# Every fifth low part of the last projections' weights is made by GpSimd in a float32 transformer layer on eight cores

### What does this kernel compute?

```python
    y_mla = mla_branch(...)      # ends in (o * silu(gate)) @ w_o_mla
    merged = jax.nn.sigmoid(m_mla) * y_mla + jax.nn.sigmoid(m_lru) * y_lru
    x = x + merged @ w_out
    ple_gate = jax.nn.sigmoid(rms_norm(x, ple_norm) @ w_ple_gate)
    x = x + (p @ w_ple) * ple_gate
    return rms_norm(x, final_norm)
```

### Which lines change?

GpSimd makes the low part of every fifth slab, counted from slab 2 of `o_mla` and ending before the last six slabs of `ple_gate`. `N` is the number of slabs. VectorE skips those slabs and counts only its own in `lo_ready`; GpSimd counts in `pool_lo_ready`, and TensorE waits for both counts. VectorE's other work keeps its places in the list.

```diff
+    BY_POOL = set(range(at[("o_mla", 0, 2)], N - 6, 5))
+    low_by_dve = [sum(n not in BY_POOL for n in range(s + 1)) for s in range(N)]
+    low_by_pool = [sum(n in BY_POOL for n in range(s + 1)) for s in range(N)]
...
             pool.memset(qr2[QK_ROPE:].bitcast(F32), 1.0).then_inc(rope_all, 1)
+            for s in sorted(BY_POOL):
+                pool.wait_ge(hi_ready, s + 1)
+                pool.tensor_tensor(low_of(s, 0, widths[s]), loaded(s, 0, widths[s]), high_of(s, 0, widths[s]).bitcast(F32),
+                                   ALU.subtract).then_inc(pool_lo_ready, 1)
...
             def low(s):
 
+                if s in BY_POOL:
+                    return
                 dve.wait_ge(hi_ready, s + 1)
...
-                pe.wait_ge(lo_ready, s + 1)
+                pe.wait_ge(lo_ready, low_by_dve[s])
+                if low_by_pool[s]:
+                    pe.wait_ge(pool_lo_ready, low_by_pool[s])
```

More of the change, by code:

```diff
@@ L306, in trunk_layer @@
         x_landed = [sem(f"x_landed{n}") for n in range(KD // 2)]
-        (hi_ready, lo_ready, slab_used, dve_step, act_step, consts_landed, late_landed, pos_landed, mask_landed, xown_landed,
+        (hi_ready, lo_ready, pool_lo_ready, slab_used, dve_step, act_step, consts_landed, late_landed, pos_landed, mask_landed, xown_landed,
          out_stored, ones_made, x_squared, x_folded, sum_done, var_ready, root_ready, diag_ready, spread_out, h_ready, h_hi, h_lo, sp_asked, sp_exp,
@@ L315, in trunk_layer @@
          norm_ready, fold_copied, folded, ple_copied, ple_folded, sig_done, lru_gated, gate_ready, x2_ready) = map(sem, (
-            "hi_ready lo_ready slab_used dve_step act_step consts_landed late_landed pos_landed mask_landed xown_landed "
+            "hi_ready lo_ready pool_lo_ready slab_used dve_step act_step consts_landed late_landed pos_landed mask_landed xown_landed "
             "out_stored ones_made x_squared x_folded sum_done var_ready root_ready diag_ready spread_out h_ready h_hi h_lo sp_asked sp_exp "
```

### What did one profiled run look like?

One profiled execution on the slowest core, in us unless ns is written; L12 is line 12 of the kernel. 1 busy time (PEld: TensorE's weight loads), 2 busy tenths in 40 slices (PEclk: granted clock), 3 DMA queues, 4 the chain that ended last, 5 costly groups with the idle time before them and its releaser, 6 DMA issues.

```text
span 764.8 us, 7689 instructions; the slowest of 8 cores (758.0 to 764.8 us)
## 1 busy us (share of the span) xinstructions
PE 676.1 (88%) x2956; PEld 539.6 (71%) x2956; DVE 618.9 (81%) x581; ACT 531.2 (69%) x481; POOL 1.4 (0%) x6
## 2 busy tenths in 40 slices
PE   1699999899998999999999996999998879597883
PEld 1487788688876787777788785977877657375562
DVE  4798889786989799677988879359776499999996
ACT  4566896788677886687885775456574469687774
POOL 0000000000000000000000000000000000000000
PEclk9999999999999999999999998599989989789897
DMA  8937587957487784858965968226795998999990
GB/s 249 336 131 246 157 268 230 311 177 242 152 257 242 237 275 148 285 196 273 309 222 182 315 217 300 69 96 220 238 294 195 324 324 284 347 339 346 345 317 27
DMA packets 32229, 185.88 MB, mean 243 GB/s; under 512 B 3840, under 2 KB 6272, under 8 KB 13248
## 3 DMA queue, kind: packets, MB, share of 16 engines
q1 hardware_dynamic: 31824, 184.97, 73.6%
q10 hardware_dynamic: 368, 0.41, 0.2%
HBM read 184.85 MB, written 0.52 MB: 242 GB/s over the span
## 4 chain that ended last, share of the span: by engine, by line
PE 52%; DVE 24%; DMA 12%; ACT 9%; issue 3%; SPq 1%; DVEq 0%; ACTq 0%
PE ps L1187 51%; DVE wlo L756 10%; DMA raw<-in_slab_ple_gate 7%; ACT whi L451 3%; DVE more_lo L756 3%; DMA xraw<-in_xt 2%; DVE xraw L950 1%; DMA raw<-in_slab_m_mla 1%; DVE h L947 1%; DMA raw<-in_slab_g_lru 1%; DMA raw<-in_slab_u 1%; DVE zt L798 1%; SPq L406 1%; DVE ii L838 1%; DVE ptl L920 1%
## 5 line engine op out<-in xcount | busy, mean ns | idle before, releaser
L756 DVE TENSOR_TENSOR wlo<-raw,whi 128x2048 fp32r<-128x2048 f32 (+2 forms) x182 | 335.9, 1890 | 38.1 <-ACT whi L451 32.2
L451 ACT ACTIVATE whi<-raw 128x2048 fp32r<-128x2048 f32 (+2 forms) x182 | 280.6, 1587 | 46.9 <-PE ps L1187 27.8
L1187 PE MATMUL ps<-h,whi 128*128 128x512 f32 x672 | 212.5, 401 | 2.9 <-DVE h L947 2.9
L1187 PEld LDWEIGHTS ps<-h,whi 128*128 128x128 f32 x672 | 127.8, 191 | 35.6 <-issue 5.0
L1187 PE MATMUL ps<-h,wlo 128*128 128x512 f32 x320 | 127.7, 399 | 0.0
L1187 PE MATMUL ps<-whi,h 128*128 128x512 f32 x272 | 79.2, 406 | 8.9 <-DVE wlo L756 8.6
L1187 PE MATMUL ps<-wlo,h 128*128 128x512 f32 x272 | 78.0, 402 | 0.0
L1187 PEld LDWEIGHTS ps<-h,wlo 128*128 128x128 f32 x320 | 60.9, 190 | 14.9
L1187 PEld LDWEIGHTS ps<-whi,h 128*128 128x128 f32 x272 | 50.4, 189 | 26.0 <-DVE wlo L756 14.4
L1187 PEld LDWEIGHTS ps<-wlo,h 128*128 128x128 f32 x272 | 52.1, 191 | 12.7
L756 DVE TENSOR_TENSOR more_lo<-more_raw,whi 128x2048 fp32r<-128x2048 f32 x22 | 49.1, 2287 | 0.4
(11 more groups left out here) (251 smaller groups left out, 974.2 us busy)
## 6 DMA issues: line engine op xcount, KB each, us to landing
raw<-in_slab_u SPq DMA_DIRECT2D x40, 512.0 KB, 9.0
raw<-in_slab_g_lru SPq DMA_DIRECT2D x16, 1024.0 KB, 7.5
raw<-in_slab_m_lru SPq DMA_DIRECT2D x16, 1024.0 KB, 8.0
raw<-in_slab_m_mla SPq DMA_DIRECT2D x16, 1024.0 KB, 7.6
raw<-in_slab_g_mla SPq DMA_DIRECT2D x16, 1024.0 KB, 7.3
raw<-in_slab_o_lru SPq DMA_DIRECT2D x16, 1024.0 KB, 7.9
raw<-in_slab_o_mla SPq DMA_DIRECT2D x9, 1024.0 KB, 8.2
raw<-in_slab_ple_gate SPq DMA_DIRECT2D x9, 1024.0 KB, 25.4
```

What stands on the lines that cost most here:

```text
L451: act.activation(high_of(s, 0, widths[s]), loaded(s, 0, widths[s]), ACT.Copy).then_inc(hi_ready, 1)
L756: dve.tensor_tensor(low_of(s, 0, widths[s]), loaded(s, 0, widths[s]), high_of(s, 0, widths[s]).bitcast(F32), ALU.subtract).then_inc(lo_rea ...
L1187: return pe.matmul(o, l, r, start=start, stop=stop, skip_group_check=True)
```

### How long did it take before?

| | us |
|---|---|
| time before, median of 2 runs (769.33 to 772.89) | 771.11 |
| the profiled execution's own time | 766.62 |
| its span on the slowest core | 764.8 |
| PE busy | 676.1 (88%) |
| DVE busy | 618.9 (81%) |
| ACT busy | 531.2 (69%) |
| POOL busy | 1.4 (0%) |
| HBM read | 184.85 MB, 242 GB/s over the span |

### What was expected?

From about 605 us, DMA transfers and VectorE were taken to bound the kernel together. At most 5 us could be won (766 us), while exclusion would add 3 to 20 us; a mild form gave 774 us, between 763 and 788.

### Did it help?

Slower: a run takes 2.3% more time than it did.

The kernel with the change took 787.41 us (median of 11 runs), the kernel before 768.95 us (median of 10 runs, taken beside it): the ratio is 1.0233, with a 95% interval of 1.0194 to 1.0272. It is 18.5 us slower. The ratio is that of the means without one slow run of each (811.49 us before, and 818.97 us after, where the cores of one die showed a lower granted clock), so it is not the quotient of the two medians.

A forecast was written before the change was run, and what follows sets the result against it.

The forecast's parts named there:

- exclusion: From about 605 us: VectorE and GpSimd keep each other out while both read two SBUF tensors; chance 0.65.
- What the transfers leave to win: From about 605 us: 20.6 us leave VectorE but transfers stay, so at most 5 us is won, giving 766 us.
- the gap in the queue: DMA queue at 620 to 640 us: its unused share, 0.18 x 20 = 3.6 us, can be won.
- GpSimd's latency: GpSimd's longer low part is hidden if it runs beside VectorE, as ScalarE's high parts lie up to five slabs ahead.
- GpSimd's time: One low part on GpSimd: 4 to 6 us, estimated as three streams of a 1.9 us memset of 2048 elements.
- Its price: If the engines exclude each other, 36 to 54 us replace 20.6 on VectorE; after overlap and catching up, plus 3 to 20 us.
- the prediction's fifth for overlap: A fifth of VectorE's added time under mutual blocking may overlap with its work on PSUM.
- the upper ends: Top figures for mutual blocking: 33 us more on VectorE, plus 20 us in time, and 790 us with nothing overlapped.
- the catching up: Last seven slabs: they arrive every 3.1 us and cost VectorE 2.3, so some 5 us is won back.
- The figure of 774: Whole kernel: the likeliest time in us, for a mild form of the engines blocking each other.

### Why was the prediction right in its direction and short in its size?

The prediction said 774 us, within 763 to 788, with a likely exclusion between GpSimd and VectorE; 787.41 us was measured, 18.5 us above the kernel before, at the upper end of the range. It gave a chance of 0.80 to a time within 2% of before and of 0.17 to one slower by over 2%; the ratio was 1.0233, and its interval (1.0194 to 1.0272) reaches to both sides of 2%. The main cause is shown: every subtraction of GpSimd, which reads SBUF for 4.5 us, held one VectorE instruction with two SBUF inputs until it had ended, 33 us over nine slabs, where moving the low parts took only 20 us off VectorE. With GpSimd reading constants beside an unchanged kernel, VectorE was busy 27.2 us more and the time rose by 27.0 us; with memsets of the same length, which read nothing, the time stayed (ratio 0.9974).

- **What the transfers leave to win.** The prediction gave at most 5 us, since the DMA share is 0.8 to 1.0. With the nine low parts taken off VectorE and only zeros written by GpSimd, VectorE was busy 19.2 us less and the ratio was 0.9989: nothing that can be measured. The limit was read rightly; the 3.6 us hoped for from the gap in the queue did not reach the end, though the gap closed (DMA share 0.99 from 620 to 640 us, where it was 0.82, each on the slowest core of its run).
- **GpSimd's latency.** It was said to be hidden, as ScalarE's high parts lie ahead. With three memsets, 5.5 us for a slab, and TensorE waiting for the third, the kernel took 769.16 us, against 770.84 before. In the change itself TensorE waited for GpSimd's low parts 0.2 to 0.9 us on each core. That holds.
- **GpSimd's time.** The estimate of 4 to 6 us, made from a memset, met 4.54 us, the shortest of the nine. The Trainium skill (GPSIMD Engine Reference, Elementwise — side-by-side cycle accounting) gives 4497 ns for an addition of two tensors with 2048 float32 in each partition. The trace agrees for this subtraction of the same size.
- **The exclusion.** It had a chance of 0.65 and is what happened. `ya<-zt,sm_mla`, issued at 665.71 us while GpSimd read until 668.58, ended at 669.13 us, and took 3.42 instead of 0.69 us; `zt<-ps,zt`, with one input in PSUM, ran within the same read at its usual 0.69 us; memsets by GpSimd stretched nothing (2288 ns for each low part, 2287 before). The Trainium skill (SBUF — State Buffer, Who interferes with whom) says that two SBUF inputs contend with a GpSimd instruction that reads SBUF and not with one that only writes, and (Summary: rules for kernel authors) that the second to issue is blocked until the first has finished. On each of these points the trace agrees.
- **Its price.** It was put at plus 3 to 20 us. Of 9 x 4.5 = 41 us of reads, 33 fell on VectorE; the prediction's fifth for overlap (8 us) was about right. VectorE's own excess was 13 us of the 18.5. The arithmetic of the upper ends does not come out: 54 us of reads less 20.6, less a fifth (10.8) and less 5 is 17.6 us and not 20, and with nothing overlapped its 33 us more would have given 804 us and not 790.
- **The step that failed** is the catching up: the last seven slabs, which arrive every 3.1 us and cost VectorE 2.3, were to win back some 5 us. They won nothing. At the end of the norm, before these slabs' low parts, VectorE on core 4 was 18.8 us later than before, counted from the end of attention, and at its last instruction 19.1 us. There was no slack to take: in the kernel before, VectorE waited for high parts 0.2 us over this whole part, so it was not waiting for arrivals in the first place. And the norm's root, the next low part, TensorE's product with it, ScalarE's copy of the sum and its next high part hang on one another: from that low part to the one after the wait it took 9.35 us after and 9.09 before.
- **A term that was left out** is idle time. Where VectorE has a low part less, it does not always get the next input sooner. On core 4 it had 12.9 us more busy time and 6.1 us more idle time than before, most of it (4.9 us) at two places where it made one low part fewer and then waited for the other engines. So the loss there is 33 us of stretches, less 20 us taken off, plus 6 us of the 20 that turned into idle time. The other kernels show the same: with nothing taken off VectorE its idle time stayed (12.0 us for 11.9, medians of the eight cores), with the nine low parts taken off and half as long reads it rose to 18.5 us although the busy time fell, and with them taken off and no reads to 30.0 us. Where 5 us less were expected 6 us more came, which is most of the 13 us between 774 and 787.
- **The figure of 774** was put between the case with the exclusion and the one without, and not in the likelier one. With reads of 4.5 us the prediction's own sum for the exclusion gives 41 - 20.6 - 8 - 5 = 7 us, or some 778 us. That the range reached 787.41 us is owed to its width, as neither the missing catch-up nor the idle time was foreseen.

It stays open how the 6 us of idle time would change with other places for the nine slabs. Filling the low parts early and reading apart gave 777.59 us, but it also cut VectorE's busy time by 8.5 us against the change, so it does not say what the idle time alone costs.

### What carries over to other kernels?

Before elementwise work with SBUF inputs goes from VectorE to GpSimd, ask what VectorE does in that time: if it is mostly two-input work in SBUF, the piece moved can cost VectorE most of GpSimd's time (3.7 of 4.5 us here) in place of its own (2.2 us). And check what else is at its limit: here 19 us less work on VectorE were worth nothing, since the weights arrived no faster, while 27.2 us more work on it cost 27.0 us. Before counting on an engine to catch up, look how long it waited for its inputs before the change; VectorE had waited 0.2 us for its high parts, and caught up nothing.

### What did the runs show of the hardware that was not expected?

- The wait lies inside the duration of the instruction, on both engines. No view of idle time or releasers names it; it is found only by comparing the duration of one form with the kernel before (4011 for 694 ns).
- The price went by what was left of GpSimd's read and not by the size of the held instruction. An addition of 128 x 1 elements took 4.32 us, 0.16 before, when GpSimd had 4.30 us left, and 4.31 to 4.35 us on the other seven cores.
- Two reads of 1024 elements held VectorE less (3.0 and 2.6 us for each slab, beside the unchanged kernel and beside the one with fewer low parts) than one of 2048 (3.6 us). They were also shorter where least was in their way (4.2 and 3.9 us for two, 4.54 for one), so it is not shown that cutting a read in two helps.
